# Dilation-16 keys laid side by side, and rearranged loads, in a hybrid decoder layer on eight cores

**Profile.** The page is one execution under the profiler, slowest core; times in us unless marked ns, Lnnn a source line. Parts: engine busy times, 40 slices in busy tenths (PEclk is TensorE's granted clock), DMA queues, the critical chain, the costliest instruction groups (busy, mean ns, idle before and its releaser), DMA issues.

```text
span 1757.4 us, 32852 instructions; the slowest of 8 cores (1741.4 to 1757.4 us)
## 1 busy us (share of the span) xinstructions
PE 1627.4 (93%) x10806; PEld 856.9 (49%) x10806; DVE 774.0 (44%) x1243; ACT 686.8 (39%) x1157; POOL 223.4 (13%) x194
## 2 busy tenths in 40 slices
PE   4898798878888699999999999999999999999999
PEld 1343344555556455555555555554444444444444
DVE  2356456667666645434434453352232331331330
ACT  3556564566656545434432443251131131131220
POOL 1223354243322200000000010010000000000000
PEclk8998899899989789999999999999999999999999
DMA  8858778465726676786574764466565665655553
GB/s 182 193 119 163 133 147 206 119 147 136 185 78 179 226 150 195 206 225 196 161 231 150 219 197 147 128 196 196 175 213 184 203 198 175 219 179 180 164 160 120
DMA packets 171553, 306.67 MB, mean 174 GB/s; under 512 B 34928, under 2 KB 79088, under 8 KB 168512
## 3 DMA queue, kind: packets, MB, share of 16 engines
q1 hardware_dynamic: 164944, 272.61, 50.8%
q0 software_dynamic: 5280, 31.61, 11.6%
q10 hardware_dynamic: 1168, 0.36, 0.1%
HBM read 290.98 MB, written 64.01 MB: 202 GB/s over the span
## 4 chain that ended last, share of the span: by engine, by line
PE 79%; DMA 7%; SPq 4%; DVE 3%; issue 3%; ACT 3%; POOL 1%; DVEq 0%; ACTq 0%; POOLq 0%
PE ps L856 25%; PE ps L865 25%; PE ps L763 8%; PE ps L841 6%; PE ps L799 5%; PE ps L826 3%; DMA ksc<-arena 2%; DMA arena<-w_in 2%; DMA mixs<-arena 2%; PE ps L832 1%; DMA arena<-xT 1%; PE ps L830 1%; DVE arena L1098 1%; ACT arena L939 1%; SPq L1226 1%
## 5 line engine op out<-in xcount | busy, mean ns | idle before, releaser
L865 PE MATMUL ps<-arena 128*128 128x512 bf16 x2048 | 457.9, 379 | 0.0
L856 PE MATMUL ps<-arena 128*128 128x512 bf16 x2048 | 452.3, 380 | 0.0
L763 PE MATMUL ps<-arena 128*128 128x512 bf16 (+1 forms) x1280 | 309.1, 392 | 6.0 <-DVE arena L990 3.1
L865 PEld LDWEIGHTS ps<-arena 128*128 128x128 bf16 x2048 | 199.7, 98 | 233.2
L856 PEld LDWEIGHTS ps<-arena 128*128 128x128 bf16 x2048 | 199.8, 98 | 232.0 <-issue 2.0
L1124 DVE TENSOR_TENSOR arena<-arena 128x512 bf16<-128x512 f32 x256 | 177.9, 695 | 257.6 <-ACT arena L970 257.3
L970 ACT ACTIVATE arena<-ps 128x512 f32<-128x512 f32 x256 | 153.1, 598 | 347.0 <-PE ps L856 346.1
L1098 DVE TENSOR_TENSOR arena<-arena 128x512 bf16<-128x512 bf16 x384 | 200.2, 537 | 188.9 <-ACT arena L939 179.3
L939 ACT ACTIVATE arena<-ps 128x512 bf16<-128x512 f32 x384 | 207.7, 593 | 123.4 <-PE ps L799 120.9
L763 PEld LDWEIGHTS ps<-arena 128*128 128x128 bf16 x1280 | 126.3, 102 | 155.1 <-issue 33.6
L799 PE MATMUL ps<-arena 128*128 128x128 bf16 x1536 | 157.4, 249 | 18.6 <-ACT arena L939 13.0
(11 more groups left out here) (68 smaller groups left out, 980.6 us busy)
## 6 DMA issues: line engine op xcount, KB each, us to landing
arena<-wup_bf SPq DMA_DIRECT2D x256, 256.0 KB, 3.0
arena<-wdn_bf SPq DMA_DIRECT2D x256, 256.0 KB, 3.0
arena<-wo_bf SPq DMA_DIRECT2D x64, 256.0 KB, 3.3
arena<-xT SPq DMA_DIRECT2D x8, 2048.0 KB, 8.7
out<-arena SPq DMA_DIRECT2D x64, 256.0 KB, 2.1
arena<-vsc SPq DMA_DIRECT2D x72, 192.0 KB, 5.4
arena<-vsc SPq DMA_DIRECT2D x16, 768.0 KB, 7.0
arena<-xT POOLq DMA_DIRECT2D x22, 512.0 KB, 11.2
```

Source lines behind the costliest of these rows:

```text
L763: t = e.matmul(o, lhsT=lhsT, rhs=rhs, start=kt == 0, stop=kt == 7)
L856: t = e.matmul(bank(k["bank"]), lhsT=wring[k["wt"] % NW][:, j, :], rhs=cT[:, j, :], start=j == 0, stop=j == 7)
L865: t = e.matmul(bank(k["bank"]), lhsT=wring[k["wt"] % NW][:, j, :], rhs=ffT[:, 8 * q + j, :], start=q + j == 0, stop=q == 3 and j == 7)
```

**Old kernel.**

| | us |
|---|---|
| three runs | 1761.78, 1778.12 (median), 1913.61 |
| profiled execution | 1758.98 |
| its span, slowest core (core 3) | 1757.4 |
| TensorE busy in the span | 1627.4 (93%) |
| VectorE, ScalarE, GpSimd busy | 774.0, 686.8, 223.4 |
| VectorE waiting for w_in between 50 and 300 us | 16.6, twice, longest 11.1 |
| load of a bias table part (`hk`), issue to landing | 14.9 (median of 6, 512 KB each) |
| GpSimd multiply 128x1024 bf16 | 1.99 each |
| last score group starts at | 1164.2 |

**Reference program.**

```
a = rms_norm(x);  u, q, k, v = split(a @ w_in)           # x: (4, 8192, 1024)
A = causal_pool(u)                                        # windows 2, 4, 8, 16, then a linear map per group
q, k = rms_norm per head; 8 heads of 64
for window, dilation in ((128,1), (512,4), (2048,16)):    # blocks of 128 keys, strided by dilation
    scores = q @ k.T + bias[t5_bucket(dist * dilation)]   # 128 queries against 256 keys, masked
    acc, l = exp(scores - max) @ v, sum(exp(scores - max))
B = sum(acc) / sum(l)                                     # weighted over the three patterns
h = x + concat(A, B) @ w_out
y = h + relu(rms_norm(h) @ w_up)^2 @ w_down
```

**Patch.**

- GpSimd copies the keys of a head pair into `K2`, where the 128 keys of each residue of dilation 16 lie side by side; scores of dilation 16 take their weights from there. `K2` takes the place of the third x buffer, so blocks from 8 on alternate between two, load one block ahead instead of two, and square later in the block.
- `rstc` moves into the place of the twelfth tile of the weight ring (`NW` 11).
- In block 3 the u groups come last; the folds of u and q both move to block 3, their loads begin a little later in blocks 1 and 2.
- The bias rows are laid out with the 8 heads innermost: one 4 KB piece for each partition, and the matmul that makes them is turned round (12 of 128x8 instead of 3 of 8x512). The store of `fd` is of 32 B pieces.
- Pool mixing of the late blocks is spaced out more, and the load of the residual comes at step 164 instead of 155.

The diff without the lines that only rename the x buffer and its semaphore:

```diff
...
 POOLW = (2, 4, 8, 16)
-NW = 12
+NW = 11
...
 
+def x_slots():
+
+    held = {}
+    count = [0, 0, 0]
+    out = []
+    for b in range(NBLK):
+        s = b % 3 if b < 8 else b % 2
+        count[s] += 32 if b else 0
+        out.append((s, held.get(s), count[s]))
+        held[s] = b
+    return out
...
 def x_load(P, b):
+    slot, last, _ = X_SLOT[b]
     if b:
-        P.bump("x_ld%d" % (b % 3), 32)
-    P.add("XL", b=b, free_mm=P.n.get("mm_end%d" % (b - 3), 0))
+        P.bump("x_ld%d" % slot, 32)
+    P.add("XL", b=b, last=last, free_mm=0 if last is None else P.n["mm_end%d" % last])
...
 POOL_GROUPS = (1, 2, 2, 3, 5, 4, 6, 4, 5, 6, 7, 8, 9, 11, 10, 12)
-POOL_PAIRS = (1, 1, 1, 2, 3, 2, 3, 2, 3, 3, 3, 3, 5, 6, 5, 6)
+POOL_PAIRS = (1, 1, 1, 2, 4, 2, 4, 2, 3, 3, 3, 3, 6, 8, 6, 8)
...
 
-    order = LAST_ORDER if b >= 7 else OWN_ORDER if b >= 4 else (["u0", "u1", "u2", "u3"] if b == 3 else []) + (HALO_ORDER if b else FIRST_ORDER)
+    order = LAST_ORDER if b >= 7 else OWN_ORDER if b >= 4 else (HALO_ORDER if b else FIRST_ORDER) + (["u0", "u1", "u2", "u3"] if b == 3 else [])
...
 
-    if b + 2 < NBLK and b:
+    if 0 < b < 6:
         put(0, lambda: x_load(P, b + 2))
+    elif 7 <= b < NBLK - 1:
+        put(0, lambda: x_load(P, b + 1))
...
     if b in (1, 2):
-        what = "uq"[b - 1]
-        put(0, lambda: w_load(P, what))
+        put(0.3, lambda: w_load(P, "uq"[b - 1]))
+    if b == 3:
         for s in range(4):
-            put(0.55 + 0.12 * s, lambda s=s: w_fold(P, what, (2 * s, 2 * s + 1)))
+            put(0.2 + 0.1 * s, lambda s=s: w_fold(P, "u", (2 * s, 2 * s + 1)))
+            put(0.6 + 0.1 * s, lambda s=s: w_fold(P, "q", (2 * s, 2 * s + 1)))
...
         for s in range(4):
-            put(0.25 + 0.1 * s, lambda s=s: x_square(P, b + 1, s, sq_next))
-        put(0.75, lambda: x_sum(P, b + 1, sq_next))
-        put(0.9, lambda: x_column(P, b + 1))
+            put((0.25 if b < 7 else 0.45) + 0.1 * s, lambda s=s: x_square(P, b + 1, s, sq_next))
+        put(0.75 if b < 7 else 0.88, lambda: x_sum(P, b + 1, sq_next))
+        put(0.9 if b < 7 else 0.95, lambda: x_column(P, b + 1))
...
 def table_first(P):
-    uses = [P.bank() for _ in range(3)]
-    P.bump("f_mm", 3)
+    bank, use = P.bank()
+    P.bump("f_mm")
     P.bump("fd_st", 16)
-    P.add("TF", uses=uses)
+    P.add("TF", bank=bank, use=use)
...
     out = [(kl_free, "KL", dict(c=c, j=j, slot=pi % 2, use=pi // 2, free=kl_free))]
+    if pi:
+        out.append((48 * pi - 12, "K2", dict(c=c, j=j, slot=pi % 2, use=pi // 2, pi=pi, free=48 * (pi - 1) + 32)))
...
         k["stores"] = {n: P.total[n] for n in ("zst0", "zst1", "zst2", "zst3", "zst4")}
+    elif kind == "K2":
+        P.bump("k2", 2)
...
+
+    def resid():
+        P.add("EARLY", mm=P.total["mm"], x_on=P.total["x_on"])
...
     proj = [t for b in range(8, 12) for t in block_thunks(P, pend, b, "pool")]
-    for t in proj[:6]:
+    for i, t in enumerate(proj[:6]):
         t()
+        if i == 4:
+            emit_load(P, "K2", dict(c=1, j=0, slot=0, use=0, pi=0, free=0))
...
     fill = spread(proj[6:], 0, 160)
-    fill += [(154, kv_end), (155, early), (186, joined)] + spread(items[:cut], 190, 386)
+    fill += [(154, kv_end), (155, early), (164, resid), (186, joined)] + spread(items[:cut], 190, 386)
...
     wdn_bf = nc.dram_tensor("wdn_bf", [8, 128, 4096], BF16).ap()
-    fd = nc.dram_tensor("fd", [8, 1536], F32).ap()
+    fd = nc.dram_tensor("fd", [1536, 8], F32).ap()
...
     wring = [C.take(2048).rearrange("p (k c) -> p k c", k=8) for _ in range(NW)]
+    rstc = C.take(2048, F32)
     assert C.at == 32768
-    hT = [C.take(16384, F32).rearrange("p (m t) -> p m t", m=8) for _ in range(2)]
+    hT = [C.take(16384, F32).rearrange("p (m t) -> p m t", m=8)]
+    K2 = C.take(8192).rearrange("p (w r i) -> p w r i", w=2, r=16)
+    hT.append(C.take(16384, F32).rearrange("p (m t) -> p m t", m=8))
...
                 ew.wait_ge(S["ld_act"], 144)
-                for i, (b, use) in enumerate(k["uses"]):
-                    if use:
-                        ew.wait_ge(S["mb%d" % b], use)
-                    e.matmul(bank(b)[0:8, :], lhsT=rb, rhs=ohs[:, i * 512:(i + 1) * 512], start=True, stop=True).then_inc(S["f_mm"], 1)
+                if k["use"]:
+                    ew.wait_ge(S["mb%d" % k["bank"]], k["use"])
+                for i in range(12):
+                    t = e.matmul(bank(k["bank"])[:, 8 * i:8 * i + 8], lhsT=ohs[:, i * 128:(i + 1) * 128], rhs=rb, start=True, stop=True)
+                t.then_inc(S["f_mm"], 1)
...
                 K, q = Kr[pi % 2], qr[hh]
+                if p == 2:
+                    ew.wait_ge(S["k2"], 2 * (pi + 1))
...
                         nb = 16 // DILS[p]
-                        lhsT = kcols(kt, p, r, kn % nb)
+                        lhsT = kcols(kt, p, r, kn % nb) if p < 2 else K2[:, wh, r, :]
...
                 dst = tabv[:, p * 8 + hg * 4:p * 8 + hg * 4 + 4, wh, :]
-                src = hk[pw][:, hg * 4:hg * 4 + 4, :]
+                src = hk[pw]
+                at = src.offset + 127 * 8 + hg * 4
...
                     dst = dst.rearrange("p h (r a) -> p h r a", r=4)
-                    src = bass.AP(src.tensor, src.offset + 127, [list(src.ap[0]), [128, 4], [-1, 4], [-4, 32]])
+                    src = bass.AP(src.tensor, at, [list(src.ap[0]), [1, 4], [-8, 4], [-32, 32]])
                 else:
-                    src = bass.AP(src.tensor, src.offset + 127, [list(src.ap[0]), [128, 4], [-1, 128]])
+                    src = bass.AP(src.tensor, at, [list(src.ap[0]), [1, 4], [-8, 128]])
...
             elif kind == "TF":
-                for i, (b, use) in enumerate(k["uses"]):
-                    ew.wait_ge(S["f_mm"], i + 1)
-                    e.tensor_tensor(out=fs[:, i * 512:(i + 1) * 512], in0=bank(b)[0:8, :],
-                                    in1=mks[:, i * 512:(i + 1) * 512], op=ALU.add).then_inc(S["mb%d" % b], 1)
+                ew.wait_ge(S["f_mm"], 1)
+                e.tensor_tensor(out=fs.rearrange("p (i h) -> p i h", h=8), in0=bank(k["bank"])[:, 0:96].rearrange("p (i h) -> p i h", h=8),
+                                in1=bass.AP(mks.tensor, mks.offset, [list(mks.ap[0]), [1, 12], [0, 8]]),
+                                op=ALU.add).then_inc(S["mb%d" % k["bank"]], 1)
...
                                 op=ALU.mult).then_inc(S["y_mul"], 1)
+            elif kind == "K2":
+                pi = k["pi"]
+                ew.wait_ge(S["kl%d" % k["slot"]], 16 * (k["use"] + 1))
+                if k["free"]:
+                    ew.wait_ge(S["sc"], k["free"])
+                for w in range(2):
+                    e.tensor_copy(out=K2[:, w], in_=Kr[k["slot"]][:, w].rearrange("p (i r) -> p r i", r=16)).then_inc(S["k2"], 1)
...
             elif kind == "TF":
-                for b, use in k["uses"]:
-                    ew.wait_ge(S["mb%d" % b], use + 1)
-                e.dma_start(out=fd, in_=fs).then_inc(S["fd_st"], 16)
+                ew.wait_ge(S["mb%d" % k["bank"]], k["use"] + 1)
+                e.dma_start(out=fd.rearrange("(i p) h -> p i h", p=128), in_=fs.rearrange("p (i h) -> p i h", h=8)).then_inc(S["fd_st"], 16)
...
                 ew.wait_ge(S["ws_q"], 8)
-                e.dma_start(out=hk[pw], in_=bass.AP(fd.tensor, pw * 256 + 1, [[1, 128], [1536, 8], [1, 128]])).then_inc(S["hk_ld%d" % pw], 16)
+                e.dma_start(out=hk[pw].rearrange("p q h -> p (q h)"), in_=bass.AP(fd.tensor, (pw * 256 + 1) * 8, [[8, 128], [1, 1024]])).then_inc(S["hk_ld%d" % pw], 16)
...
```

More of the change, by code:

```diff
@@ L38, in _bias_consts @@
     oh = np.zeros((32, 6 * 256), np.float32)
-    mk = np.zeros((8, 6 * 256), np.float32)
+    mk = np.zeros((6 * 256,), np.float32)
     for p, dil in enumerate(DILS):
@@ L50, in _bias_consts @@
                 else:
-                    mk[:, pw * 256 + at] = NEG
-    return oh, mk
+                    mk[pw * 256 + at] = NEG
+    return oh, np.ascontiguousarray(mk.reshape(12, 128).T)
 def _host_consts(half):
@@ L104, in join @@
         self.steps.append(dict(kind="JOIN", totals={n: self.total[n] for n in names if n in self.total}))
+def x_slots():
[8 more added lines that the diff above has]
+    return out
+X_SLOT = x_slots()
 def x_load(P, b):
+    slot, last, _ = X_SLOT[b]
     if b:
-        P.bump("x_ld%d" % (b % 3), 32)
-    P.add("XL", b=b, free_mm=P.n.get("mm_end%d" % (b - 3), 0))
+        P.bump("x_ld%d" % slot, 32)
+    P.add("XL", b=b, last=last, free_mm=0 if last is None else P.n["mm_end%d" % last])
 def x_square(P, b, s, eng):
@@ L160, in proj_group @@
     elif what == "u":
+        if b == 3:
+            P.halo_u = (bank, use)
         if own and e == 0:
             P.bump("u_carry")
+            k["halo_u"] = P.halo_u
     if what == "v":
@@ L573, in build @@
     c_oh = din("c_oh", [32, 1536])
-    c_mk = din("c_mk", [8, 1536])
+    c_mk = din("c_mk", [128, 12])
     c_id = din("c_id", [128, 128])
@@ L661, in build @@
     ohs = T.take(6144, F32)[0:32, :]
-    mks = T.take(6144, F32)[0:8, :]
```

(26 more changed lines are left out.)

**Outcome.** Run time went up by 1.3%.

The changed kernel is slower. Its runs took 1772.51, 1785.26, 1786.81 and 1941.05 us (median 1786.03); beside the kernel before, the ratio is 1.0127, 95% interval 1.0083 to 1.017. The prediction said 1724 us.

The account below looks back on a forecast made before the run. TensorE was taken as the limit from 607 us on, transfers and the score-exponential-product chain before. Terms 15 + 8 + 7 + 12 - 4 = 38 us off the shortest time, 1762 us, gave 1724 us, range 1700 to 1752.

Parts of the forecast that it names:

- 4 us lost: Costs: two strided GpSimd copies per head pair, 3 to 5 us each, partly in the projection stretch, and later x loads.
- the stride of 16 keys in the weight load is the likely reason: Score matmuls of dilation 16: eight take 0.95 us, other dilations 0.45, blamed on the strided read of keys as weights.
- 15 us were counted for the groups of scores behind 607 us: From 607 us on, TensorE nearly always busy: about 31 groups of eight dilation-16 scores give back 0.5 us each.
- the 23 us: Keys side by side, whole kernel: 15 us from score groups after 607 us plus 8 us from those before.
- Counting half for the groups ahead of 607 us: Before 607 us, TensorE has gaps: the other 33 groups of dilation-16 scores count half, 8 us saved.
- 7 us for the folds: Folds moved to block 3: VectorE's 16.6 us wait for u and q weights goes, part returns later; 7 us saved.
- 12 for the bias rows: Around a 25.42 us key store, TensorE idles 18 of 50 us; 4 KB instead of 512 B pieces save 12 us.
- the late loads of x in its 4 us: Loads of x begin a block later; their cost is counted together with the GpSimd copies as 4 us lost.
- the eleven tiles at nothing: Weight ring: eleven weight tiles instead of twelve cost nothing.
- The prediction's own way to the slower side, 1775 us: At each head pair, copies of 10 us or more delay scores and projections: 8 times 6 us, gaps swallowing earlier gains.

**Why the prediction was wrong.**

- **Main cause of the outcome.** The copies on GpSimd hold VectorE. Sixteen copies of 4.0 us were added, two per head pair; while one ran, VectorE's multiply of the exponentials by the bias table, of 0.42 us by itself, lasted until it ended, and up to 8.2 us where two ran in a row. Every attention step needs such a multiply between its exponential and its product, so TensorE was busy only 11.9 of 31.7 us under four pairs of copies in the stretch where attention runs beside projections, and its waits for such multiplies grew there from 5.4 to 20.4 us (core 3, without and with copies). With the copies left out and all the rest of the change kept, the kernel took 1747.5 us, ratio 0.989, in place of 1786.0 us, ratio 1.013. With the copies made but unused it took 1775.7 us, so it is their running that costs, not a wait of the scores for them. The first output matmul, which ends that stretch, came at 592.6 us without copies, at 619.8 with unused ones, at 619.2 in the changed kernel and at 607.8 before the change.
- **The step that failed first: "4 us lost" for the costs.** The duration was estimated well (3 to 5 us each, measured 4.0). (GpSimd's 128x1024 multiply, from which it was worked out, has a mean of 2.04 us in the trace before, not 1.99; nothing hangs on that.) What failed was to charge it only to GpSimd's own order of work. Measured: 27 us up to the first output matmul and 4 us behind it. Of the first, core 3 shows 24.7 us: 15.6 us more idle and 9.1 us more for the same 2823 matmuls, at a granted clock of 0.88 for 0.93. That GpSimd's own work was not what waited is seen there too: VectorE's waits for its results were 1.6 us with and without the copies. The trace of the kernel before held the sign: the same VectorE multiply had a median of 426 ns and a maximum of 2489 ns, and four of them took 4.81 us while GpSimd ran two squares:

```profile
433.98 4.37 POOL L1158 TENSOR_TENSOR arena<-arena 128x1024 bf16<-128x1024 bf16 x2
...
434.49 4.81 DVE L1098 TENSOR_TENSOR arena<-arena 128x512 bf16<-128x512 bf16 x4
```

- **What the notes on the chip say to this.** The Trainium skill, page "SBUF — State Buffer", section "SBUF: two separate sides", states that VectorE and GpSimd share a pair of ports as an exclusive lock held for a whole instruction, and that a VectorE instruction with two SBUF inputs needs it against a GpSimd instruction that reads SBUF. By that rule the multiply (two SBUF inputs) blocks; the trace agrees (four multiplies done only after 9.90 us around copies of 7.64 us), and with the copies on ScalarE no multiply lasted over 2.5 us. It agrees in two other VectorE instructions of core 3 as well: one with a single SBUF input never lasted over 693 ns in the changed kernel (80 of them, median 684; one ran its 0.68 us in the midst of two copies), and one with two lasted up to 3811 ns (32 of them, median 682), but no more than 693 ns in the kernel without copies.
- **The second step that failed: "the stride of 16 keys in the weight load is the likely reason".** The change laid the keys side by side, and 15 us were counted for the groups of scores behind 607 us and 8 for those ahead of it. The slow rows were read rightly (eight scores of dilation 16 take 0.95 us to the next group's start, others 0.45), but those scores differ from the others in two strides, and the cause was put on one without a row that separates them. With only the keys side by side this pitch was 0.91 us and the stretch from the first output matmul to the last score shortened by 2 us (548.8 to 546.9); with only the queries side by side the pitch was 0.50 us and it shortened by 13 us (to 536.0). The change bought the wrong operand, and the 23 us were about 2. Counting half for the groups ahead of 607 us failed as well: with either operand side by side the stretch before the first output matmul did not shorten (329.3 and 328.7 us, before 328.8). Each of these is one traced run.
- **The early terms, 7 us for the folds and 12 for the bias rows: near in sum, by luck as far as the bias rows go.** The first score came 20.8 us earlier without the copies (258.2 against 279.0 us). But the bias rows alone did not bring it forward (280.7 us) and took 0.3% off the kernel. The wait of VectorE for the u and q weights (16.6 us before, 15.4 with the bias rows alone) is absent from the trace with late folds, and TensorE's 122.7 busy us of the 150 from 50 us on became 141.3 in the kernel without copies. The idle time at 150 to 200 us was read as a matter of the 512 B pieces, because a key store ran beside them; with 4 KB pieces it stayed (33.55 us busy of 50, against 32.25), and it went only with the late folds (44.17). The loads of the bias rows themselves landed later with the new rows alone (median 20.7 us for 14.9) and sooner together with the late folds (9.6 without copies). The folds were not moved alone, so how much the two need each other is open.
- **Two x buffers, late squares, eleven weight tiles.** The prediction had the late loads of x in its 4 us and the eleven tiles at nothing. About right: without the copies the stretch from the first score to the first output matmul is 5.6 us longer (334.4 against 328.8 us), and the one behind it no longer (548.3 against 548.8 us).
- **The sum again, by what was measured:** 20.8 us early, less 5.6 for the x buffers and their like, plus 0.5 behind the first output matmul, less 30.9 for the copies (in which the 2 us of the keys are already counted) is 15 us slower at the last score. The shortest times differ by 17 us (1772.5, and 1755.6 of the kernel before in the same comparison), the ratio stands for 22. The prediction's own way to the slower side, 1775 us, had the right place (each of the 8 head pairs, at some 6 us) and the wrong mechanism: copies of 10 us or more that scores wait for. That its figure lies near the measured one is luck.

**What to carry to other kernels.**

Before work is moved to GpSimd because it is idle, look at what VectorE does meanwhile: if it has instructions with two SBUF inputs on the critical path, a GpSimd instruction that reads SBUF can count there with its full length, as the copies (8.2 us for two) and the squares did here, and a maximum far over the median in VectorE's rows (2489 ns over 426 before the change) shows it beforehand. When a slow matmul differs from a fast one in both operands, swap the columns of one operand at a time for neighbouring ones in a throwaway kernel, and pay for a new layout only then. A layout that helps is better made where the data are written (not tried here) than by a copy in the loop: 16 copies of 4.0 us were paid for 0.04 us per group of eight scores.

**What the runs showed of the hardware.**

- The strided side that sets TensorE's pace was the moving one. 128 query columns with a stride of 4 elements (8 bytes) held eight matmuls at 0.91 to 0.95 us; side by side it was 0.50. Weights with a stride of 16 elements (32 bytes) cost 0.04 us per eight, although each weight load by itself took longer, a median of 144 ns with the stride and 115 ns without it (eight loads each, in the kernel before and in the one with only the keys side by side). The Trainium skill's page "SBUF — State Buffer", section "SBUF: two separate sides", in its part on Door 1, states that SBUF needs at least two accesses to each line of 16 bytes for full bandwidth, and that bf16 can be strided by up to 8 elements for free. For the queries' stride of 4 the trace disagrees, and the measurement decides. For the keys' stride of 16 the longer weight loads agree, but they hardly reach the pace.
- A copy of 128x2048 bf16 read with a stride of 16 elements took 4.0 us on GpSimd and 3.87 us on ScalarE, where a square of half as many neighbouring elements takes 1.04 us.
- The copies cost TensorE both waits and clock. In the 356.5 us stretch of the changed kernel its granted clock was 0.88 of full, without copies 0.93 in its 331.8 us; it was idle 84.2 and 68.6 us, and the same 2823 matmuls were busy 272.3 and 263.2 us. Idle time alone does not order the clocks: the kernel before, idle 63.5 us in its 328.3, had 0.91. What sets the clock there was not tested.
